# Samples' cached values by casting loads, keys through three float32 slots, and smaller edits to four other stages of a decoder layer

### Which function is being tuned?

```python
h  = RMSNorm(x)
q, k, v, z_conv, z_mq, z_gate = split(h @ w_in)
A  = dilated_attention(q, k, v)              # windows (128,1), (512,4), (2048,16); samples: over cache_k, cache_v (2048 rows)
C  = conformer(glu(z_conv))                  # causal depthwise convolution of width 31
M  = cross_attention(z_mq, 256 memory tokens)
x1 = x + w_out(sigmoid(g_a)*A + sigmoid(g_c)*C + sigmoid(g_m)*M)
y  = x1 + HierMoE(RMSNorm(x1))               # 32 experts, top 2 of one group
k_win_sample = concat([cache_k, k])[4:]      # also an output, float32, each cache moved by 4 rows
v_win_sample = concat([cache_v, v])[4:]
```

### What was edited?

- Values of the samples: GpSimd issues loads that cast to bfloat16 into two slots; SyncE no longer loads or stores them, and ScalarE no longer casts them. The copy of a value cache from DRAM to DRAM now takes 2044 of its 2048 rows.
- Keys: both halves of all samples turn round in three float32 slots; the store of the strided half is split in two.
- Prompt queries: the ScalarE copy out of PSUM goes; VectorE scales straight from PSUM.
- Memory branch: the reciprocal of the denominators is taken by VectorE, not by Ln and Exp on ScalarE.
- Experts: the transposes of the next unit's rows and their evacuations come after the first quarter of a unit, not the third; gate and up matmuls signal once; an overflow weight comes in one gather, not two.

```diff
-        kv32 = [A.alloc([4, 512], F32) for _ in range(4)]
-        vsb = A.alloc([8, 512], BF16)
+        kv32 = [A.alloc([4, 512], F32) for _ in range(3)]
+        vsb = [A.alloc([8, 512], BF16) for _ in range(2)]
...
         def pe_q_proj(e, c):
-                e.wait_ge(act_done.sem, at["q out", c - 1])
+                e.wait_ge(dve_done.sem, at["q scale", c - 1])
+                e.wait_ge(act_done.sem, at["q sq", c - 1])
...
         def act_q_sq(e, c):
-            e.activation(out=qf[c % 2][0:rows, 0:nt].rearrange("p t g d -> p t (g d)"), in_=bank(0, nt).rearrange("p (t x) -> p t x", t=nt)[0:rows, :, 0:384],
-                         func=AF.Copy).then_inc(act_done.sem, 1)
...
         def dve_q_rot(e, c):
-                    ins = e.scalar_tensor_tensor(out=qf[c % 2][0:rows, i, g, :], in0=qf[c % 2][0:rows, i, g, :],
+                    ins = e.scalar_tensor_tensor(out=qf[c % 2][0:rows, i, g, :], in0=bank(i)[0:rows, g * 128:(g + 1) * 128],
...
         def act_copy(e, i):
-                e.dma_start(out=vws[b, 0:1536].rearrange("(g r) h d -> g (r h d)", r=16)[:, 0:NB_],
-                            in_=cache_v[b, 0:1536].rearrange("(g r) h d -> g (r h d)", r=16)[:, 2048:2048 + NB_]).then_inc(bgv_out.sem, 16)
+                nb = 2044 * 512
+                e.dma_start(out=vws[b].rearrange("t h d -> (t h d)")[0:nb].rearrange("(p n) -> p n", p=128),
+                            in_=cache_v[b].rearrange("t h d -> (t h d)")[2048:2048 + nb].rearrange("(p n) -> p n", p=128)).then_inc(bgv_out.sem, 16)
...
         def pool_samp(e):
+            for b in range(NSB):
+                sl = b % 2
+                if b >= 2:
+                    e.wait_ge(pe_done.sem, at["so", b - 2])
+                e.dma_start(out=vsb[sl][:, 0:4, :], in_=cache_v[b, 1536:2048].rearrange("(p j) h d -> p j (h d)", j=4)).then_inc(v_in[sl].sem, 16)
+                e.dma_start(out=vsb[sl][0:96, 4:8, :], in_=cache_v[b, 0:1536].rearrange("(p r) h d -> p r (h d)", r=16)[:, 0:4, :]).then_inc(v_in[sl].sem, 16)
...
+        def sp_k_store(e, n):
+            b, i, sl = n // 2, n % 2, n % 3
+            dst = kws[b]
+            e.wait_ge(kv_in[sl].sem, at["kv in", n])
+            if i == 0:
+                e.dma_start(out=dst[1532:2044].rearrange("(p j) h d -> p j (h d)", j=4), in_=kv32[sl]).then_inc(kv_out[sl].sem, 16)
+            else:
+                e.dma_start(out=dst[12:252].rearrange("(p r) h d -> p r (h d)", r=16)[:, 0:4, :], in_=kv32[sl][1:16]).then_inc(kv_out[sl].sem, 16)
+                e.dma_start(out=dst[252:1532].rearrange("(p r) h d -> p r (h d)", r=16)[:, 0:4, :], in_=kv32[sl][16:96]).then_inc(kv_out[sl].sem, 16)
...
         def sp_cache(e):
+            for n in range(2 * NSB):
+                b, i, sl = n // 2, n % 2, n % 3
+                src = cache_k[b]
+                if n >= 3:
+                    sp_k_store(e, n - 3 + 1)
+                    e.wait_ge(kv_out[sl].sem, at["kv out", n - 3])
+                    e.wait_ge(pe_done.sem, at["sk tr", (n - 3) // 2, 4 * ((n - 3) % 2) + 3])
+                if i == 0:
+                    e.dma_start(out=kv32[sl], in_=src[1536:2048].rearrange("(p j) h d -> p j (h d)", j=4)).then_inc(kv_in[sl].sem, 16)
+                else:
+                    e.dma_start(out=kv32[sl][0:96], in_=src[0:1536].rearrange("(p r) h d -> p r (h d)", r=16)[:, 0:4, :]).then_inc(kv_in[sl].sem, 16)
+                if n == 2:
+                    sp_k_store(e, 0)
+            sp_k_store(e, 2 * NSB - 2)
+            sp_k_store(e, 2 * NSB - 1)
...
         def act_mq(e):
-                    e.activation(out=rden, in_=bank(6), func=AF.Ln).then_inc(act_done.sem, 1)
-                    e.activation(out=rden, in_=rden, func=AF.Exp, scale=-1.0).then_inc(act_done.sem, 1)
...
         def dve_mq(e):
-                    e.wait_ge(act_done.sem, at["mem rden", i])
+                    e.wait_ge(pe_done.sem, at["mem d", i])
+                    if i > 0:
+                        e.wait_ge(dve_done.sem, at["moT", i - 1])
+                    e.reciprocal(out=rden, in_=bank(6)).then_inc(dve_done.sem, 1)
+                    e.wait_ge(dve_done.sem, at["mem rden", i])
...
         def pool_wov(e, u, j):
-            for q in range(2):
-                e.indirect_dma_start(out=df[:, q * 2048:(q + 1) * 2048], out_offset=None, in_=w_rows[j], in_offset=bass.IndirectOffsetOnAxis(ap=widx[:, u:u + 1], axis=0),
-                                     element_offset=q * 2048, bounds_check=e_bound[1], oob_is_err=False).then_inc(wov_in[j].sem, 16)
+            e.indirect_dma_start(out=df, out_offset=None, in_=w_rows[j], in_offset=bass.IndirectOffsetOnAxis(ap=widx[:, u:u + 1], axis=0),
+                                 bounds_check=e_bound[1], oob_is_err=False).then_inc(wov_in[j].sem, 16)
...
         def pe_moe(e):
-                    if c == 0 and s > 0:
-                        pe_down(e, s - 1)
-                    if c == 2 and s + 1 < len(UNITS):
-                        pe_row_tr(e, s + 1)
+                    if c == 0:
+                        if s + 1 < len(UNITS):
+                            pe_row_tr(e, s + 1)
+                        if s > 0:
+                            pe_down(e, s - 1)
...
         def act_moe(e):
                     if c == 0:
                         act_cast(e, 3 + 2 * s, 1)
+                        if s + 1 < len(UNITS):
+                            evac_xT(e, s + 1, 0)
                         if s > 0:
                             act_res(e, s - 1)
...
         def dve_moe(e):
                     if c == 0:
                         dve_cast(e, 3 + 2 * s, 0)
+                        if s + 1 < len(UNITS):
+                            evac_xT(e, s + 1, 1)
                         if s > 0:
                             dve_res(e, s - 1)
```

More of the change, by code:

```diff
@@ L181, in build_program @@
         NMK = 5
-        kv_in = [line("kv_in%d" % i, 16) for i in range(4)]
-        kv_out = [line("kv_out%d" % i, 16) for i in range(4)]
+        kv_in = [line("kv_in%d" % i, 16) for i in range(3)]
+        kv_out = [line("kv_out%d" % i, 16) for i in range(3)]
+        v_in = [line("v_in%d" % i, 16) for i in range(2)]
         mk_in = [line("mk_in%d" % i, 16) for i in range(NMK)]
@@ L1034, in act_q_sq @@
             at.mark(act_done, "q sq", c)
-            if c >= 2:
-                e.wait_ge(act_done.sem, at["qb", c - 2])
-                e.wait_ge(dve_done.sem, at["q turn", c - 2])
-            e.activation(out=qf[c % 2][0:rows, 0:nt].rearrange("p t g d -> p t (g d)"), in_=bank(0, nt).rearrange("p (t x) -> p t x", t=nt)[0:rows, :, 0:384],
-                         func=AF.Copy).then_inc(act_done.sem, 1)
-            at.mark(act_done, "q out", c)
         def act_q_cast(e, c):
@@ L1114, in dve_q_rot @@
             e.wait_ge(pool_done.sem, at["q rstd", c])
-            e.wait_ge(act_done.sem, at["q out", c])
+            if c >= 2:
+                e.wait_ge(act_done.sem, at["qb", c - 2])
+                e.wait_ge(dve_done.sem, at["q turn", c - 2])
             for i in range(nt):
                 for g in range(3):
-                    ins = e.scalar_tensor_tensor(out=qf[c % 2][0:rows, i, g, :], in0=qf[c % 2][0:rows, i, g, :],
+                    ins = e.scalar_tensor_tensor(out=qf[c % 2][0:rows, i, g, :], in0=bank(i)[0:rows, g * 128:(g + 1) * 128],
                                                  scalar=qss[c % 2][0:rows, i * 3 + g:i * 3 + g + 1], in1=gq[0:rows, :], op0=ALU.mult, op1=ALU.mult)
@@ L1509, in pool_samp @@
         def pool_samp(e):
+            for b in range(NSB):
[3 more added lines that the diff above has]
+                e.dma_start(out=vsb[sl][:, 0:4, :], in_=cache_v[b, 1536:2048].rearrange("(p j) h d -> p j (h d)", j=4)).then_inc(v_in[sl].sem, 16)
+                at.mark(v_in[sl])
+                e.dma_start(out=vsb[sl][0:96, 4:8, :], in_=cache_v[b, 0:1536].rearrange("(p r) h d -> p r (h d)", r=16)[:, 0:4, :]).then_inc(v_in[sl].sem, 16)
+                at.mark(v_in[sl], "v in", b)
             e.wait_ge(pe_done.sem, at["sk tr", NSB - 1, 3])
-            e.wait_ge(kv_out[0].sem, at["kv out", 0, NSB - 1])
+            e.wait_ge(kv_out[0].sem, at["kv out", 2 * NSB - 2])
             e.dma_start(out=wmq, in_=w_in[:, 3584:4096].rearrange("(p k) f -> p k f", k=8)).then_inc(w0_in.sem, 16)
@@ L1515, in build_program @@
         KROWS = (128, 128, 128, 128, 96, 96, 96, 96)
-        def sp_cache(e):
[L1518 to L1539, removed]
@@ new lines, in sp_k_store @@
+        def sp_k_store(e, n):
[6 more added lines that the diff above has]
+                e.dma_start(out=dst[12:252].rearrange("(p r) h d -> p r (h d)", r=16)[:, 0:4, :], in_=kv32[sl][1:16]).then_inc(kv_out[sl].sem, 16)
+                at.mark(kv_out[sl])
+                e.dma_start(out=dst[252:1532].rearrange("(p r) h d -> p r (h d)", r=16)[:, 0:4, :], in_=kv32[sl][16:96]).then_inc(kv_out[sl].sem, 16)
+            at.mark(kv_out[sl], "kv out", n)
@@ new lines, in sp_cache @@
+        def sp_cache(e):
```

(64 more changed lines are left out.)

### What does the profiler show before the change?

How to read it: one execution, slowest core, us unless ns; L and a number is a source line. 1 busy time by engine, 2 the same in 40 slices (tenths; PEclk the granted TensorE clock), 3 DMA queues, 4 the chain that set the end, 5 groups by cost and what they waited for, 6 DMA issues and landing times.

```text
span 2722.1 us, 38182 instructions; the slowest of 8 cores (2556.6 to 2722.1 us)
## 1 busy us (share of the span) xinstructions
PE 1721.6 (63%) x12056; PEld 1093.7 (40%) x12056; DVE 1307.6 (48%) x2295; ACT 846.1 (31%) x1345; POOL 492.4 (18%) x584
## 2 busy tenths in 40 slices
PE   2778886753224225743999994477777777777710
PEld 1435554323223222421444463355555555555510
DVE  2665552259999503446444456443334333333433
ACT  1434442123223223622222223133333333333400
POOL 1322221000000002300000010233333333333200
PEclk9999997876555557866999996688888888888865
DMA  7668757567777776571544296288878788888568
GB/s 141 160 121 152 152 140 149 102 175 269 249 246 262 268 248 136 127 134 46 132 114 112 88 325 194 76 270 267 259 251 267 261 275 265 268 255 262 164 225 285
DMA packets 161914, 536.91 MB, mean 197 GB/s; under 512 B 45377, under 2 KB 61889, under 8 KB 144073
## 3 DMA queue, kind: packets, MB, share of 16 engines
q1 hardware_dynamic: 99305, 388.60, 44.5%
q10 hardware_dynamic: 6000, 85.00, 12.2%
q0 software_dynamic: 56416, 60.88, 11.7%
HBM read 578.99 MB, written 216.66 MB: 292 GB/s over the span
## 4 chain that ended last, share of the span: by engine, by line
PE 46%; DMA 24%; DVE 9%; issue 6%; another core or an unknown queue 6%; ACT 5%; POOL 2%; SPq 1%; DVEq 0%; ACTq 0%; POOLq 0%
DMA arena<-cache_k 10%; PE psum L2420 7%; PE psum L2424 6%; PE psum L2396 6%; PE psum L1901 6%; DMA kws<-arena 6%; PE psum L1908 3%; DMA arena<-yks 2%; PE psum L1988 2%; PE psum L945 2%; PE psum L2372 2%; DMA arena<-q_norm_g 1%; DMA y<-arena 1%; PE psum L2016 1%
## 5 line engine op out<-in xcount | busy, mean ns | idle before, releaser
L1419 DVE SCALAR_TENSOR_TENSOR arena<-arena 128x2048 f32<-128x2048 f32 (+1 forms) x240 | 316.3, 1318 | 26.5 <-DVE arena L1419 1.8
L2420 PE MATMUL psum<-arena 128*128 128x256 bf16 x1536 | 226.6, 295 | 144.3 <-ACT arena L2441 96.3
L1577 PE MATMUL psum<-arena 96*128 96x96 f32 (+1 forms) x512 | 100.9, 359 | 298.8 <-DMA arena<-cache_k 292.7
L2424 PE MATMUL psum<-arena 128*128 128x256 bf16 x1536 | 240.8, 298 | 57.7 <-issue 57.5
L2531 DVE TENSOR_TENSOR arena<-psum,arena 128x256 bf16<-128x256 f32 x192 | 81.5, 425 | 378.4 <-ACT arena L2457 192.6
L2420 PEld LDWEIGHTS psum<-arena 128*128 128x128 bf16 x1536 | 154.8, 104 | 198.0 <-issue 162.7
L2396 PE MATMUL psum<-arena 128*128 128x512 bf16 x768 | 202.9, 421 | 7.5 <-ACT arena L2478 6.3
L1577 PEld LDWEIGHTS psum<-arena 96*128 96x128 f32 (+1 forms) x512 | 78.0, 195 | 319.8 <-issue 317.4
L2424 PEld LDWEIGHTS psum<-arena 128*128 128x128 bf16 x1536 | 161.4, 106 | 101.2 <-issue 70.3
L2457 ACT ACTIVATE arena<-psum 128x256 f32<-128x256 f32 x192 | 73.5, 383 | 413.2 <-PE psum L2424 188.8
L1901 PE MATMUL psum<-arena 128*128 128x512 bf16 (+1 forms) x960 | 192.0, 344 | 8.8 <-ACT arena L1454 8.6
(11 more groups left out here) (332 smaller groups left out, 2887.3 us busy)
## 6 DMA issues: line engine op xcount, KB each, us to landing
arena<-w_eg SPq DMA_DIRECT2D x128, 512.0 KB, 3.9
arena<-w_eu SPq DMA_DIRECT2D x128, 512.0 KB, 4.4
arena<-w_ed SPq DMA_DIRECT2D x128, 512.0 KB, 4.1
kws<-cache_k ACTq DMA_DIRECT2D x16, 2304.0 KB, 13.5
vws<-cache_v ACTq DMA_DIRECT2D x16, 2304.0 KB, 14.4
arena<-xin SPq DMA_DIRECT2D x32, 512.0 KB, 6.0
arena<-cache_k SPq DMA_DIRECT2D x16, 1024.0 KB, 17.4
arena<-cache_v SPq DMA_DIRECT2D x16, 1024.0 KB, 15.1
```

Of the source, the lines that this page charges most:

```text
L1419: e.scalar_tensor_tensor(out=dst, in0=src, scalar=convw[:, j, i:i + 1], in1=dst, op0=ALU.mult, op1=ALU.add).then_inc(dve_done.sem, 1)
L1577: ins = e.transpose(out=bank(2 + i % 2)[:, h * 128:h * 128 + rows], in_=kv32[j // 4][0:rows, j % 4, h * 128:(h + 1) * 128], identity=ident ...
L2420: ins = e.matmul(out=bk[:, 0:CAP], lhsT=wg_[:, k, c * 128:(c + 1) * 128], rhs=xT[s % 2][:, k, :], start=(k == 0), stop=(k == 7))
L2424: ins = e.matmul(out=bk[:, CAP:2 * CAP], lhsT=wu_[:, k, c * 128:(c + 1) * 128], rhs=xT[s % 2][:, k, :], start=(k == 0), stop=(k == 7))
```

### How fast was the old version?

| | |
|---|---|
| median of 3 runs (lowest to highest) | 2753.37 us (2737.84 to 2758.92) |
| profiled execution's own time | 2724.32 us |
| its span, slowest core | 2722.1 us |
| PE, DVE, ACT, POOL busy | 63%, 48%, 31%, 18% |
| DMA packets, bytes, mean | 161914, 536.91 MB, 197 GB/s |
| chain that ended last | PE 46%, DMA 24%, DVE 9% |

### Faster or slower?

| | before | after |
|---|---|---|
| median of 4 runs (lowest to highest), us | 2745.61 (2727.66 to 2758.92) | 2626.59 (2613.39 to 2635.88) |
| profiled execution's own time / span, us | 2724.32 / 2722.1 | 2613.39 / 2610.7 |
| PE, DVE, ACT, POOL busy | 63%, 48%, 31%, 18% | 65%, 52%, 29%, 18% |
| DMA mean, GB/s | 197 | 200 |

What follows compares the result with a forecast made beforehand. The samples' load and store rounds and the experts' waits for transposes were taken to carry the change. 2753 - 90 - 65 + 40 + 10 = 2648 us; expected 2645 us, between 2570 and 2715, faster by over 1% at 0.87.

Steps and rivals of the forecast that it cites:

- Experts, 65 us off: Experts' stage: transposing the next unit's rows two quarters earlier removes most of a 139 us TensorE wait; 65 us saved.
- the 139 us of TensorE's waits for the transposed rows: Experts: TensorE stands 139 us ahead of the gate matmuls, waiting for transposes evacuated on ScalarE and VectorE.
- The weight stream, which the forecast took to be at its pace already: Experts: weights already stream at 250 GB/s, so with casts and downs they fill in some of the removed wait.
- Queries' scale straight from PSUM, worth nothing: Prompt queries' projection: dropping the ScalarE copy gains nothing, as TensorE waits only 2.8 us in all for it.
- Larger value copies, 10 us: Whole value copies add 30 MB read and written in stretches that TensorE sets; some contention, 10 us lost.
- Samples' stage, 90 us off: Samples' stage with the memory weights' load: shorter load and store rounds take 80 to 110 us off, 90 in the sum.
- A sample's round: Samples' stage: a round moves 5.3 MB instead of 7.1, taking 21 us; 16 samples need about 335 us, not 440.
- The other bound named, the taps on VectorE: Samples' stage: convolution taps on VectorE run till about 925 us, so the stage can't end before about 935.
- The load of the memory weights, forecast as partly hidden: End of the samples' stage: the 20.6 us load of memory weights is partly hidden behind the convolution taps.
- Memory branch, 40 us lost: Memory branch: 16 VectorE reciprocals of 512 elements lengthen an iteration from about 3.9 to about 6.4 us; 40 us lost.
- the 3.35 us for a reciprocal: Memory branch: a VectorE reciprocal of 512 elements takes 3.35 us, from 258 ns for 16 elements and 1753 for 256.

### Why the prediction came near, and which of its steps missed

The forecast was 2645 us and the measured time 2627 us, but the sum reached it by errors that cancel, which is luck. **The main cause of the measured 119 us is that the experts' stage no longer falls behind on some cores.** In the kernel before it took 836 and 860 us on cores 4 and 5 of the profiled execution, 744 us on core 7, and 693 to 706 us on the other five, where it streams weights with the DMA always busy. After the change it takes 693 to 703 us on all eight. With the experts' edits alone (early transposes of the next unit's rows, whole gathers of the overflow weights, joined signals), the kernel took 2589 us and the experts 698 to 710 us on all eight cores, so they bring the whole gain. In 19 executions of kernels that have all of these edits, no core is 60 us behind the fastest one; of the kernel before that holds for 2 of the 14 executions that have each core's span on record. The rest of the change together costs some 30 us (0.957 of the kernel before, against 0.947). The change without the experts' edits was not run.

- *Experts, 65 us off.* The direction was right and the size was not: 166 us on the slowest core, some 10 us or less on those that had not fallen behind. The step that failed was to read the 139 us of TensorE's waits for the transposed rows as the stage's own. Such waits stood on the cores that fell behind (149, 139 and 121 us on cores 4, 5 and 7) and hardly elsewhere (39 us on core 6, some 5 us or less on cores 0 to 3). A look at each core's share of the stage would have shown 860 beside 693 us for the same instructions. The weight stream, which the forecast took to be at its pace already, had room too: 264 GB/s on core 5 before and 320 after. Nor was it the transposes alone: with them put back after the third quarter, the kernel took 2676 us; with only the overflow weights' gathers in halves again, 2643 us.
- *Why a core falls behind* is open. On core 5 TensorE stopped inside chains of matmuls with no releaser in the trace (39.8 us in 600), mostly just behind the transposes, and the DMA share was 0.83; core 0 had no such pauses. But the pauses alone do not tell a slow core: core 7 fell behind with 13 us of them, and core 6 had 33 us and did not, nor did core 0 after the change with 27 us in the up matmuls. Nor do they belong to the transposes: with those early and the gathers in halves, the core that took 761 us had 78 us of pauses in the up matmuls, nearly all of them ahead of the transposes, and 23 us within these. What makes TensorE pause was not tried, and that the pauses delay the casts, which free the slots that the weights are loaded into, is argued and not shown.
- *Queries' scale straight from PSUM, worth nothing.* This step was wrong by 95 us in its stage, as large a miss as that in the experts. The forecast looked at the 2.8 us that TensorE had waited for the ScalarE copy, and not at what the copy did: it freed the two PSUM banks 0.8 us after the square. Without it the next projection waits for sum, power and scale as well, 96 us in all. The items follow one another every 10.3 us, and 36 of them need 371 us, which is the stage (378, before 283). The granted clock in that stage fell from 0.91 to 0.84, and the projection's matmuls from a mean of 343 to 417 ns. With the copy put back attention took 287 to 291 us, and the kernel 2578 us.
- *Larger value copies, 10 us.* Too small, and hidden by the step above. In the changed kernel the long attention gave the copies time (DMA share 0.75). With the queries' ScalarE copy put back, the value copies ran over into the next stage and held up its loads: that stage took 189 to 199 us, and the kernel won only 48 us. With the value copies small again as well, the stage took 123 to 132 us and the kernel 2501 us, 78 us less; as that kernel leaves a part of the values' output unwritten, this is the price of the added bytes, and not what a whole kernel would gain. The Trainium skill, "Trainium Kernel Development and Optimization", section Key Constraints, says that transfers issued by SyncE, ScalarE and GpSimd share the same 16 DMA engines and interleave. By that rule a copy issued on ScalarE's queue can delay SyncE's and GpSimd's loads, and the trace agrees: 87.7 us of waiting for the load of the memory tokens (27.2 us with small copies), at a DMA share of 0.94 in the attention ahead of it.
- *Samples' stage, 90 us off.* Right in its mechanism: it lost 114 us on the slowest core (464 to 350 us). A sample's round was forecast at 21 us (5.3 MB at 250 GB/s) and took 17: the profile counts the casting loads by the bfloat16 bytes that they write (GpSimd's queue moved 14.7 MB more than before, 0.9 MB a sample), so a round is 4.5 MB, at 268 GB/s and a DMA share of 1.00. The other bound named, the taps on VectorE, is what sets the stage's end now: 346 us of taps in a stage of 350. The load of the memory weights, forecast as partly hidden, is hidden altogether. With the keys in two slots in lock-step the kernel took 2607 us, so taking the values out of the round did it, not the third slot.
- *Memory branch, 40 us lost.* Right: 82 became 126 us, and the 3.35 us for a reciprocal, drawn from two smaller ones, was measured as 3350 ns. The Trainium skill, "VectorE: DVE Perf Modes", section "First, the fixed hardware budget", describes the reciprocal as an iterative divide. The trace bears out that it is dear: 3350 ns against 692 ns for a multiplication on as many float32 elements, 512 a partition.

Forecast terms: -90, -65, +40, +10, 0. Measured on the slowest cores: -114, -166, +44, about +24 (convolution input 11 and output stage 13 longer, of which the copies' share is not separated), +95. That is 117 us off; a few us more in the front and elsewhere leave the 111 us by which the two profiled executions differ.

### What carries over to other kernels?

Read the stage that you want to change on every core before you take its waits as its own: the same instructions took 860 us on one core and 693 us on another, and the whole gain lay in that gap. A copy out of PSUM that nobody waits for can still be what frees the bank; ask what the next writer will wait for once it is gone. And when two errors can hide each other, as a long stage hid the larger copies here, price a term with the neighbouring one put back.

### What did the runs show of the hardware that was not expected?

- In the 12 executions of the kernel before that fell behind and have each core's span, the slow cores were all four of one die nine times and one pair three times, on one chip always among cores 4 to 7 and on the other among cores 0 to 3. Two with a pair: 2716, 2739 us on cores 0 and 1, and 2555 to 2586 on the other six; 2698, 2733 on cores 6 and 7, and 2548 to 2621 elsewhere. The Trainium skill, "HBM Reference", section "Specifications (TRN2)", says that two cores of a pair share the bandwidth of one memory. That would fit, but no run here shows that the memory is the cause, and in the profiled execution of the kernel before core 7 was slow (744 us) and core 6 was not (693 us).
- VectorE's reciprocal costs 258, 1753 and 3350 ns for 16, 256 and 512 elements a partition: about 6.2 ns an element.
- A core that streams expert weights moved 317 to 325 GB/s at a DMA share of 0.99 or 1.00 (1800 to 2400 us, before and after); on the cores that fell behind before it was 264, 271 and 306 GB/s.
